# Residual additions by column halves, POOL's first subtractions in quarters, second transposes behind the fourth slab

**Profile.** How to read it: one execution, slowest core, us unless ns; L and a number is a source line. 1 busy time by engine, 2 the same in 40 slices (tenths; PEclk the granted TensorE clock), 3 DMA queues, 4 the chain that set the end, 5 groups by cost and what they waited for, 6 DMA issues and landing times.

```text
span 1914.0 us, 28081 instructions
## 1 busy us (share of the span) xinstructions
PE 1864.6 (97%) x10416; PEld 1499.7 (78%) x10416; DVE 801.9 (42%) x1286; ACT 468.9 (25%) x1145; POOL 1084.0 (57%) x713
## 2 busy tenths in 40 slices
PE   8998999999999999999999999999999999999999
PEld 7785578888888887657888888887885788888887
DVE  4645856765570055672323321113528332223200
ACT  3125633222230044563211110111326221111100
POOL 6754244766666565344566666665544456666663
PEclk9998999999999999999999999999999999999999
DMA  5330022333332232111232332323221123333232
GB/s 161 110 91 12 2 78 66 101 97 99 101 105 92 73 97 81 58 32 55 89 99 92 94 99 94 105 67 98 82 64 36 45 89 98 99 99 98 91 97 88
DMA packets 122557, 159.50 MB, mean 83 GB/s; under 512 B 8546, under 2 KB 83810, under 8 KB 122465
## 3 DMA queue, kind: packets, MB, share of 16 engines
q1 hardware_dynamic: 122465, 158.21, 26.6%
HBM read 155.04 MB, written 2.10 MB: 82 GB/s over the span
## 4 chain that ended last, share of the span: by engine, by line
PE 89%; DVE 6%; ACT 3%; issue 1%; DMA 0%; SPq 0%; DVEq 0%; ACTq 0%
PE ps L856 26%; PE ps L858 26%; PE ps L857 26%; PE ps L1285 3%; PE ps L1258 2%; PE ps L866 1%; PE ps L1363 1%; PE ps L1333 1%; PE ps L1349 1%; DVE gains L2526 1%; ACT tok L1888 1%; PE ps L1044 1%; DVE tok L2424 1%; DVE ps L2553 0%; DVE nmax L2412 0%
## 5 line engine op out<-in xcount | busy, mean ns | idle before, releaser
L471 POOL TENSOR_TENSOR w_lo<-raw,w_hi 128x1024 fp32r<-128x1024 f32 (+1 forms) x256 | 605.4, 2365 | 21.4
L469 POOL TENSOR_SCALAR w_hi<-raw 128x1024 fp32r<-128x1024 f32 (+1 forms) x256 | 270.0, 1055 | 493.8 <-PE ps L858 459.7
L856 PE MATMUL ps<-xt_hi,w_hi 128*128 128x512 f32 (+2 forms) x1096 | 420.9, 384 | 0.9 <-ACT tok L2062 0.9
L858 PE MATMUL ps<-xt_hi,w_lo 128*128 128x512 f32 (+2 forms) x1096 | 420.3, 384 | 0.0
L857 PE MATMUL ps<-xt_lo,w_hi 128*128 128x512 f32 (+2 forms) x1096 | 420.3, 383 | 0.0
L856 PE MATMUL ps<-w_hi,xt_hi 128*128 128x512 f32 (+3 forms) x672 | 259.5, 386 | 7.6 <-DVE tok L2561 4.5
L858 PE MATMUL ps<-w_hi,xt_lo 128*128 128x512 f32 (+3 forms) x672 | 255.6, 380 | 0.0
L857 PE MATMUL ps<-w_lo,xt_hi 128*128 128x512 f32 (+3 forms) x672 | 255.3, 380 | 0.0
L2247 DVE TENSOR_TENSOR ps<-ps,gains 128x512 f32<-128x512 f32 x132 | 92.1, 698 | 373.5 <-PE ps L858 373.4
L856 PEld LDWEIGHTS ps<-xt_hi,w_hi 128*128 128x128 f32 (+1 forms) x1096 | 205.4, 187 | 42.2 <-POOL w_lo L485 1.3
L857 PEld LDWEIGHTS ps<-xt_lo,w_hi 128*128 128x128 f32 (+1 forms) x1096 | 205.4, 187 | 40.7
(11 more groups left out here) (324 smaller groups left out, 2192.4 us busy)
## 6 DMA issues: line engine op xcount, KB each, us to landing
raw<-in_w_up SPq DMA_DIRECT2D x88, 256.0 KB
raw<-in_l_w_gate SPq DMA_DIRECT2D x88, 256.0 KB
raw<-in_l_w_up SPq DMA_DIRECT2D x88, 256.0 KB
raw<-in_l_w_down SPq DMA_DIRECT2D x40, 512.0 KB
raw<-in_l_w_in SPq DMA_DIRECT2D x36, 512.0 KB
raw<-in_w_down SPq DMA_DIRECT2D x20, 512.0 KB
raw<-in_l_w_o SPq DMA_DIRECT2D x16, 512.0 KB
raw<-in_w_in SPq DMA_DIRECT2D x12, 512.0 KB
```

What stands on the lines that cost most here:

```text
L469: e.tensor_scalar(w_hi[:, s, 0:width], r, 1.0, 0.0, ALU.mult, ALU.add).then_inc(split, 1)
L471: e.tensor_tensor(w_lo[:, s, 0:width], r, w_hi[:, s, 0:width].bitcast(F32), ALU.subtract).then_inc(split, 1)
L856: e.matmul(o, s_hi, m_hi, start=start, stop=False)
L858: return e.matmul(o, s_lo, m_hi, start=False, stop=stop)
```

**Timings so far.**

| what | before |
|---|---|
| time, median of 3 runs (us) | 1919.16 (1918.77 to 1919.76) |
| the profiled execution: its own time, its span (us) | 1915.74, 1914.0 |
| mean granted TensorE clock | 0.992 |
| TensorE busy | 1864.6 us, 97% |
| VectorE, ScalarE, POOL busy | 801.9, 468.9, 1084.0 us |
| the chain that ended last, by engine | PE 89%, DVE 6%, ACT 3%, issue 1% |
| POOL's subtraction, L471, 128x1024 for nearly all | mean 2365 ns |

**Reference program.**

```python
def rms_norm(x, g):
    xf = x.astype(jnp.float32)
    y = xf * lax.rsqrt(jnp.mean(xf * xf, axis=-1, keepdims=True) + RMS_EPS)
    return (y * g.astype(jnp.float32)).astype(x.dtype)

    # hybrid_layer, its end
    mixed = jnp.concatenate([o_nsa, o_swa], axis=-1) @ w_out
    h = h + rms_norm(mixed, attn_post_norm)          # chain 1: out1 -> n3 -> up1

    hn = rms_norm(h, ffn_pre_norm)
    u = causal_dwconv(hn @ w_up, conv_w, conv_b)
    gate, up = jnp.split(u, 2, axis=-1)
    y = (jax.nn.gelu(gate, approximate=True) * up) @ w_down
    return h + rms_norm(y, ffn_post_norm)            # chain 2: down1 -> n5 -> in2

    # the second block begins
        h = rms_norm_2(x, norm_g)
        proj = h @ w_in
```

**Patch.** The residual additions of the two chains go by column half first and by tile second, and each half of each tile is counted on its own. In chain 1 the transposes of the first 512 columns wait for the first halves alone; in chain 2 they wait for all four additions of a pair. ScalarE takes the high parts of both pairs ahead of the squares, and VectorE the low parts ahead of the next norm's variance. POOL's subtraction is done in four instructions of 128x256 for the four slabs of `up1`'s first group. In `in2` the second pair's transposes stand behind the fourth slab of the first pair, not the third. The PSUM banks of chain 1's transposes are taken in another order, and one wait follows it.

```diff
@@ split_slab
-    def split_slab(e, grp, s, width):
+    def split_slab(e, grp, s, width, step=SLAB):
...
-        e.tensor_tensor(w_lo[:, s, 0:width], r, w_hi[:, s, 0:width].bitcast(F32), ALU.subtract).then_inc(split, 1)
+        for a in range(0, width, step):
+            b = min(a + step, width)
+            m = e.tensor_tensor(w_lo[:, s, a:b], r[:, a:b], w_hi[:, s, a:b].bitcast(F32), ALU.subtract)
+        m.then_inc(split, 1)
@@ POOL's program
         split_all(e, ph["out1"], 1)
-        split_all(e, ph["up1"])
+        for s in range(4):
+            split_slab(e, ph["up1"].g0, s, SLAB, SLAB // 4)
+        split_all(e, ph["up1"], 1)
@@ pe_project
-                    if p == 0 and s == 2:
+                    if p == 0 and s == 3:
                         pe_turn_pair(e, xt, 1)
@@ banks, and pe_turn_pair
-    BY_PAIRS = {"n3": EVEN + ODD, "n5": EVEN[:2] + ODD[:2] + EVEN[2:] + ODD[2:]}
+    BY_PAIRS = {"n3": LOW[:2] + HIGH[:2] + LOW[2:] + HIGH[2:], "n5": EVEN[:2] + ODD[:2] + EVEN[2:] + ODD[2:]}
...
-        e.wait_ge(*at({"n3": "out1_res", "n5": "down1_res"}[name], 2 * p + 2))
         for j in range(4):
+            if name == "n3" and j % 2 == 0:
+                e.wait_ge(*at("out1_res", 4 * p + 2 + j))
+            if name == "n5" and j == 0:
+                e.wait_ge(*at("down1_res", 4 * p + 4))
@@ pe_up
-                            e.wait_ge(*at(f"{xt}_lo", j + 1))
+                            e.wait_ge(*at(f"{xt}_lo", (1, 3, 3, 4)[j]))
@@ act_pair_turned
-        e.wait_ge(*at(f"{post}_res", 2 * p + 2))
-        if p == 0:
-            for j in range(4):
-                act_high(e, od, norm, j)
+        for j in range(4):
+            act_high(e, od, norm, 4 * p + j)
+        e.wait_ge(*at(f"{post}_res", 4 * p + 4))
         for t in (2 * p, 2 * p + 1):
             act_norm_square(e, od, norm, t)
         if p == 1:
             act_rstd(e, od, norm, 1, NT, 0, 2)
-            for j in range(4):
-                act_high(e, od, norm, 4 + j)
@@ dve_out (dve_out1 has the same change)
-                for t in pair:
-                    for c in range(2):
+                for c in range(2):
+                    for t in pair:
...
-                            *(od.done(*at(f"{name}_res", t + 1)) if c else od.own()))
+                            *od.done(*at(f"{name}_res", 4 * p + 2 * c + t % 2 + 1)))
+                for j in range(4):
+                    dve_low(e, od, norm, 4 * p + j)
                 if p:
                     dve_norm(e, od, norm, up)
-                for j in range(4):
-                    dve_low(e, od, norm, 4 * p + j)
```

More of the change, by code:

```diff
@@ L124, in build @@
     POSTS = ("out1", "down1")
-    share("out", "res", [(p, NT if p in POSTS else 2 * NT) for p in OUTS])
+    share("out", "res", [(p, 2 * NT) for p in OUTS])
     share("out", "sq", [(p, 2 * NT) for p in POSTS])
@@ L430, in mid1 @@
         def mid1():
-            gain_load(e, "down1", at("out1_res", NT))
+            gain_load(e, "down1", at("out1_res", 2 * NT))
         sp_ffn(e, ph["up1"], ph["down1"], A["w_up"][0], A["w_up"][0], DFF, A["w_down"][0], mid1)
@@ L2389, in dve_out1 @@
             dve_refine(e, od, name, p + 1, 2, 8 + 4 * p, 2)
-            for t in pair:
-                for c, src in ((0, out1_gained[:, t, 0:W]), (1, bank(4 + t))):
+            for c in range(2):
+                for t in pair:
+                    src = bank(4 + t) if c else out1_gained[:, t, 0:W]
                     cs = slice(c * W, (c + 1) * W)
```

**Effect.** Change in run time: -0.22%.

| what | before | after |
|---|---|---|
| time, median of 20 runs each (us) | 1920.62 (1917.77 to 1923.26) | 1916.82 (1909.74 to 1920.05) |
| ratio, with its 95% interval | | 0.9978 (0.9971 to 0.9985) |
| the profiled execution: its own time, its span (us) | 1915.74, 1914.0 | 1909.74, 1908.0 |
| TensorE busy | 1864.6 us | 1861.1 us |

By the ratio the kernel became 4.2 us faster (0.0022 x 1920.62, with the interval 2.9 to 5.6; the two medians differ by 3.8), where 7.4 us were forecast.

The account below looks back on a forecast made before the run. TensorE, 97% busy, was taken to set the pace. Gains of 4.9 us (first chain) and 2.8 us (second), less 0.3 us for the late norm, gave 7.4 us: 1911.8 us, between 1909.3 and 1915.6, chance of faster 0.88.

Parts of the forecast that it names:

- First chain: TensorE's 3.32 us wait before the first pair's transposes and the slow clock after it go: 3.2 plus 1.7, 4.9 us gained.
- Quarters: First chain: POOL's subtractions in quarters hold each of two SBUF-only VectorE instructions about 0.6 us, some 3 us off.
- The column order: First chain: additions by column half let half of the transposes go two additions, 1.4 us, earlier.
- Second chain: Twelve matmuls fill 2.2 us of the 3.10 us transpose wait, 0.6 us new wait: net 1.6, with clock 2.8 us.
- The clock behind that wait: Second chain: 1.2 us gained from the clock, beside the net 1.6 us of wait.
- The late norm: Second chain: squares and row scales come about 2 us later, but TensorE has a chunk left; costs 0.3 us.
- a way to the other side: Pieces hold VectorE anew, wait stays; late row scales delay copies some 4 us: 1923 us; chance of slower 0.03.

**Why the prediction missed.**

The main cause of the outcome, 4.2 us faster (ratio 0.9978, 0.9971 to 0.9985): in the first chain, from the output projection to the FFN, VectorE's short instructions no longer stand behind POOL's whole-slab subtractions. TensorE's wait of 3.32 us and the low clock behind it (0.63 for 4.6 us) are gone, and that chain is 5.3 us shorter in the trace (31.55 to 26.23 us between the same two POOL copies). With the four subtractions made whole again, and all else of the change kept, the time was 0.9999 of before (0.9989 to 1.0009) and the wait 2.65 us. Part of this gain was given back in the second chain, which became 1.5 us longer (48.03 to 49.50 us); with that chain's part of the change alone the kernel took 1.0014 of before (1.0004 to 1.0025).

Point by point:

- *First chain, forecast 4.9 us, 3.2 of wait and 1.7 of clock.* Right: 5.3 us. TensorE is busy in all of its 26.23 us, at a granted clock of 1.00, where 4.6 us stood at 0.63 before.
- *Quarters hold VectorE for about 0.6 us in place of up to 2.3; some 3 us off.* Right: the refinement on 128x2 went from 2.27 to 0.60 us, and the two additions that read only SBUF from 3.67 to 2.33 us, 3.0 us in all. The Trainium skill, in "SBUF — State Buffer", section "Who interferes with whom", says that a VectorE instruction with two SBUF inputs contends with a GpSimd instruction that reads SBUF, for the whole instruction. The trace agrees: before the change an addition with one of its inputs in PSUM took 0.74 us at 298.32 us beside a whole subtraction (297.94 to 300.60 us), and the next one, with both in SBUF, took 2.17 us and ended behind it.
- *The column order lets half of the transposes go 1.4 us earlier.* Too much, though it cost the sum nothing. Without the quarters the wait only shrank from 3.32 to 2.65 us, because the order puts the two additions that POOL can hold next to each other (4.26 us for two). With the quarters TensorE came free at 296.06 us and all four additions were done at 296.54, so the order covered about 0.5 us at most; that is an estimate from these rows, as the quarters without the order were not run.
- *Second chain, the transposes behind the fourth slab: 2.2 us of the wait filled, 0.6 us of new wait on the low parts.* Right: the 3.10 us wait became 0.92 and 0.62 us, and the transposes took 1.97 us in place of 3.34. The clock behind that wait was counted at 1.2 us; the account by marks leaves about 1.0 us for it.
- *The late norm costs only 0.3 us, since the row scales come about 2 us later and TensorE still has a chunk to work through.* This is the step that failed. The row scales are used by ScalarE's copies of the projection's first chunk, and TensorE needs those banks for the second. They ended 4.0 us behind the last residual addition before (682.57 to 686.54), and 12.5 us behind it after (674.96 to 687.46). The order explains about 3.8 us of the 8.5 between the two (the variance comes 6.2 us behind the last addition in place of 2.4), where 2 were forecast. The other 4.7 us, of which the forecast had nothing, are three instructions on four columns, held for 1.95, 0.97 and 2.25 us beside POOL's copies and whole subtractions of the next four slabs. POOL began these only after the row scales before (690.65 us). Now the norm is later, and POOL is sooner, as TensorE frees the slots sooner: 5.3 us behind the last addition (680.26 us) in place of 8.1. TensorE waits 2.38 us for the first copy, and the projection's second chunk then takes 1.65 us longer (16.37 to 18.02 us), 0.76 at the pace of the late copies and 0.89 by a clock that stood at 0.70 for 5.75 us: 4.0 us in all, where 0.3 were counted. Forecast for the second chain was 2.5 us faster, measured 1.5 us slower; 3.7 us of these 4.0 are this step.
- With the four subtractions of the next slabs in quarters as well, and the order unchanged, the wait was 0.19 us, the clock stayed at 1.00, the second chain took 46.30 us (3.2 less than with the change alone) and the kernel 0.9966 of before (0.9952 to 0.9979). So it was the holding, more than the order, that turned the gain round in the trace; the two timings, 0.9966 and 0.9978, overlap in their intervals.

With what the marks show, the sum is 5.32 - 1.47 = 3.85 us, inside the measured 2.9 to 5.6. The forecast also named a way to the other side, with two parts: pieces that hold VectorE anew, so that the first wait stays, and late row scales that hold up the copies by some 4 us. The first did not happen (the wait is gone). The second did, at 4.0 us; the sum had only 0.3 us for it.

How much of the second chain's loss would stay with whole subtractions and the norm back ahead of the high and low parts, but the transposes left behind the fourth slab, was not tried.

**What to carry to other kernels.**

When short VectorE instructions lie on TensorE's path, look at what POOL runs beside them, not at their size: one on 128x2 took 2.27 us here, nearly as much as POOL's whole subtraction of 2.40. Cutting POOL's instruction in four cost POOL 0.4 us per slab here (2.83 against 2.40 us) and brought the hold of one small instruction down to 0.6 to 0.7 us. When a piece of VectorE's work is moved to a later place, check the new place for the same neighbour; a slack that was enough for its old length need not be enough for its held one. And count a wait of TensorE together with the low clock that may follow it, and a late copy together with the pace of the copies behind it.

**What the runs showed of the hardware.**

- POOL's plain copy (one SBUF input) holds VectorE as well: the 128x4 multiply took 0.97 us beside it. And a 128x4 VectorE instruction with a single SBUF input (`row_scale<-rstd`, 0.17 us before) was held for 2.25 us by a subtraction. The instructions held for 1.95, 0.97, 2.25 and 2.27 us each ended 0.01 to 0.03 us behind the POOL instruction beside them, and POOL took longer where VectorE's instructions came in between: four quarters took 2.83 us undisturbed and 3.72 us with them.
- In the two chains each wait of TensorE of 2.65 us or more (2.65, 3.01, 3.10, 3.29, 3.32) was followed by a granted clock near the lower of the two levels (1.2 GHz of 2.4) for some 3 to 5 us, 0.54 to 0.65 on the mean. A shorter wait goes either way. One of 2.1 to 2.2 us near 77 us was followed by 0.57 to 0.60 over 4 us in five of the six traces, and by 1.00 in the sixth, that after the change. One of 2.4 us was followed by 0.70 for 5.7 us in two traces and by 1.00 in a third, the kernel with `up1` whole:

```profile
703.30:709.00 5.70, 5.68 (x22) 3.96 (x23) 0.73 (x2) 4.79 (x19) 5.21 (x3) 1.00 0.44 139
```

  By this its second chain took 48.56 us where the same code took 49.50 and 49.39.
- Between 56 and 165 us, which no edit touches, the mean granted clock was 0.91, 0.94, 0.86, 0.89, 0.88 and 0.89 in the six traces, and the start of the first chain moved between 290.96 and 302.63 us. A single profiled span is therefore no measure of a change of 4 us; stretches between marks are.
